# Routing of a mixture-of-experts layer: unpermuted normalised rows, wider rank products, permutation by token tile

**Profiler page.** How to read it: one execution, slowest core, us unless ns; L and a number is a source line. 1 busy time by engine, 2 the same in 40 slices (tenths; PEclk the granted TensorE clock), 3 DMA queues, 4 the chain that set the end, 5 groups by cost and what they waited for, 6 DMA issues and landing times.

```text
span 2419.2 us, 30880 instructions
## 1 busy us (share of the span) xinstructions
PE 2128.5 (88%) x11532; PEld 1339.3 (55%) x11532; DVE 859.8 (36%) x1818; ACT 730.8 (30%) x1392; POOL 27.0 (1%) x31
## 2 busy tenths in 40 slices
PE   7999899999799998888769988999979998898892
PEld 5977766879633333333268776678776333333331
DVE  3566655454720000000075756543565000000002
ACT  2257466342311111111123655635332111111111
POOL 0000000000000000000010000000000000000001
PEclk9999999999799999999979999999979999999996
DMA  7284111115069899999832112121232899999994
GB/s 218 99 277 161 70 36 70 70 70 201 9 267 396 340 413 412 401 413 419 314 105 76 47 70 70 36 70 70 105 139 107 362 380 380 409 412 404 408 410 147
DMA packets 94937, 536.28 MB, mean 222 GB/s; under 512 B 21536, under 2 KB 23968, under 8 KB 69920
## 3 DMA queue, kind: packets, MB, share of 16 engines
q1 hardware_dynamic: 78448, 482.74, 49.9%
q0 software_dynamic: 2928, 29.89, 3.6%
q10 hardware_dynamic: 13440, 22.03, 2.5%
HBM read 510.51 MB, written 45.09 MB: 230 GB/s over the span
## 4 chain that ended last, share of the span: by engine, by line
PE 79%; DVE 10%; ACT 5%; issue 4%; DMA 1%; POOL 1%; ACTq 0%; DVEq 0%; POOLq 0%
PE bank L886 22%; PE bank L900 13%; PE bank L620 9%; PE bank L621 9%; PE bank L622 9%; PE bank L874 3%; PE bank L694 3%; PE bank L729 2%; DVE hid L1715 2%; PE bank L894 2%; ACT sg L1211 2%; ACT wH L1011 1%; PE bank L887 1%; PE bank L743 1%; PE bank L631 1%
## 5 line engine op out<-in xcount | busy, mean ns | idle before, releaser
L886 PE MATMUL bank<-ring,xw 128*64 128x512 f32 x1344 | 589.0, 593 | 4.4 <-DVE xw L1712 4.4
L887 PE MATMUL bank<-ring,xw 128*64 128x512 f32 x1344 | 589.0, 594 | 0.0
L1715 DVE TENSOR_TENSOR hid<-sg,bank 64x512 f32<-64x512 f32 x84 | 58.0, 692 | 931.0 <-ACT sg L1211 930.6
L886 PEld LDWEIGHTS bank<-ring,xw 128*64 128x64 f32 x1344 | 184.3, 137 | 364.7 <-issue 364.7
L900 PE MATMUL bank<-ring,hidT 128*64 128x512 f32 x672 | 334.3, 650 | 25.7 <-issue 25.7
L901 PE MATMUL bank<-ring,hidT 128*64 128x512 f32 x672 | 335.4, 651 | 0.0
L620 PE MATMUL bank<-wH,hH 128*128 128x256 f32 x832 | 240.5, 289 | 11.4 <-DVE hL L1325 5.3
L622 PE MATMUL bank<-wH,hL 128*128 128x256 f32 x832 | 237.3, 285 | 0.0
L621 PE MATMUL bank<-wL,hH 128*128 128x256 f32 x832 | 236.3, 284 | 0.0
L1211 ACT ACTIVATE sg<-bank 64x512 f32<-64x512 f32 x84 | 49.4, 588 | 527.5 <-PE bank L887 527.5
L900 PEld LDWEIGHTS bank<-ring,hidT 128*64 128x64 f32 x672 | 94.9, 150 | 204.2 <-issue 202.8
(11 more groups left out here) (253 smaller groups left out, 2893.8 us busy)
## 6 DMA issues: line engine op xcount, KB each, us to landing
ring<-in_w_exp_gate SPq DMA_DIRECT2D x64, 2048.0 KB, 9.2
ring<-in_w_exp_up SPq DMA_DIRECT2D x64, 2048.0 KB, 14.1
ring<-in_w_exp_down SPq DMA_DIRECT2D x64, 2048.0 KB, 12.2
ring<-in_w_in SPq DMA_DIRECT2D x22, 2048.0 KB, 7.9
ybuf<-ysb ACTq DMA_DIRECT2D x168, 128.0 KB, 8.4
ring<-in_w_out SPq DMA_DIRECT2D x4, 2048.0 KB, 8.0
ring<-in_w_mem_kv SPq DMA_DIRECT2D x2, 2048.0 KB, 12.9
ring<-in_w_up_a SPq DMA_DIRECT2D x2, 2048.0 KB, 30.5
```

The source lines that it names most:

```text
L886: first = pe.matmul(bank[q][0:WIN, :], xw[q][:, k, :], g[:, k, :], start=(k == 0), stop=(k == KT - 1))
L887: last = pe.matmul(bank[q][WIN:P, :], xw[q][:, k, :], u[:, k, :], start=(k == 0), stop=(k == KT - 1))
L1715: dve.tensor_tensor(hid[q][WIN:P, :], sg[q][WIN:P, :], bank[q][WIN:P, :], ALU.mult).then_inc(done, 1)
```

**Starting point.**

- median of three runs: 2422.81 us
- the profiled execution: 2421.09 us
- its span: 2419.2 us
- mean granted TensorE clock: 0.947
- PE busy, share of span: 2128.5 us, 88%
- DVE busy: 859.8 us, 36%
- ACT busy: 730.8 us, 30%
- chain that ended last: PE L874 (permutation): 3%

**Task.**

```python
h2 = rms_norm(x, norm2_g[l])                      # (512, 1024)
experts, weights = hier_route(h2, ...)            # top group of 4, then top 2 of its 8 experts
flat_e = experts.reshape(-1)                      # 1024 (token, expert) pairs
order = jnp.argsort(flat_e)
buf = zeros.at[dest].set(h2[stok])                # rows gathered in order of expert
hid = jax.nn.silu(xb @ w_gate[e]) * (xb @ w_up[e])
y = ybuf[dest] * sw[:, None]                      # x = x + sum over the two experts
```

**Patch.** The rows xnH and xnL keep the feature order of xres, and the permutation reads its 128 weights of a block at a stride of 8 elements. The ranks are formed by wider products, one per distance between token tiles. In the permutation, four banks are filled together: the token tile is the outer loop, the block the inner one. The semaphore of pick is raised for each token tile.

```diff
             pe.wait_ge(sel_ready, l + 1)
-            for t in range(TT):
-                for u in range(t + 1):
-                    mm = pe.matmul(bank[1][:, t * NE:(t + 1) * NE], upper[:] if u == t else ones[:], cand[:, u, :],
-                                   start=(u == 0), stop=(u == t))
+            chosen = cand[:].rearrange("p t e -> p (t e)")
+            pe.matmul(bank[1][:, 0:TT * NE], upper[:], chosen, start=True, stop=False)
+            for u in range(1, TT):
+                pe.matmul(bank[1][:, u * NE:TT * NE], ones[:], chosen[:, 0:(TT - u) * NE], start=False, stop=(u == TT - 1))
...
             for q in range(NQ):
-                pe.wait_ge(pick_ready, NQ * l + q + 1)
-                for k in range(KT):
+                for k0 in range(0, KT, 4):
                     g = cnt_["perm"]
-                    cnt_["perm"] += 1
-                    wait(pe, perm_out, g - 3)
+                    cnt_["perm"] += 4
                     for t in range(TT):
-                        for part in (xnH, xnL):
-                            mm = pe.matmul(bank[4 + g % 4][:, 0:QW], part[:, t, k * P:(k + 1) * P], pick[:, q % 2, t, :],
-                                           start=(t == 0 and part is xnH), stop=(t == TT - 1 and part is xnL))
-                    mm.then_inc(perm_done, 1)
+                        if k0 == 0:
+                            pe.wait_ge(pick_ready, TT * (NQ * l + q) + t + 1)
+                        for k in range(4):
+                            if t == 0:
+                                wait(pe, perm_out, g + k - 3)
+                            for part in (xnH, xnL):
+                                cols = part[:, t, :].rearrange("p (d k) -> p k d", k=KT)[:, k0 + k, :]
+                                mm = pe.matmul(bank[4 + (g + k) % 4][:, 0:QW], cols, pick[:, q % 2, t, :],
+                                               start=(t == 0 and part is xnH), stop=(t == TT - 1 and part is xnL))
+                            if t == TT - 1:
+                                mm.then_inc(perm_done, 1)
...
-                act.activation(xnH[:, t, :].rearrange("p (k d) -> p k d", k=KT), xres[:, t, :].rearrange("p (d k) -> p k d", k=KT),
-                               ACT.Copy, scale=rstd[:, t:t + 1]).then_inc(xn_high, 1)
+                act.activation(xnH[:, t, :], xres[:, t, :], ACT.Copy, scale=rstd[:, t:t + 1]).then_inc(xn_high, 1)
...
-                low, high = (x[:, t, :].rearrange("p (k d) -> p k d", k=KT) for x in (xnL, xnH))
-                ins = dve.scalar_tensor_tensor(out=low, in0=xres[:, t, :].rearrange("p (d k) -> p k d", k=KT),
-                                               scalar=rstd[:, t:t + 1], in1=high.bitcast(F32), op0=ALU.mult, op1=ALU.subtract)
+                ins = dve.scalar_tensor_tensor(out=xnL[:, t, :], in0=xres[:, t, :], scalar=rstd[:, t:t + 1],
+                                               in1=xnH[:, t, :].bitcast(F32), op0=ALU.mult, op1=ALU.subtract)
...
                 for t in range(TT):
-                    ins = dve.scalar_tensor_tensor(out=pick[:, q % 2, t, :], in0=iota[:], scalar=desth[:, 1, t:t + 1],
+                    dve.scalar_tensor_tensor(out=pick[:, q % 2, t, :], in0=iota[:], scalar=desth[:, 1, t:t + 1],
                                                    in1=pick[:, q % 2, t, :].bitcast(F32),
-                                                   op0=ALU.is_equal, op1=ALU.add)
-                ins.then_inc(pick_ready, 1)
-                own(pick_ready)
+                                                   op0=ALU.is_equal, op1=ALU.add).then_inc(pick_ready, 1)
+                    made[pick_ready.name] = made.get(pick_ready.name, 0) + 1
+                dve.wait_ge(pick_ready, made[pick_ready.name])
```

**Outcome.** Run time went up by 1.9%.

The changed kernel takes 2469.68 us (median of 4 runs, 2468.03 to 2472.63) against 2423.04 us before: ratio 1.0194, 95% interval 1.0177 to 1.0212, so 46.6 us slower. The profiled execution has a span of 2466.2 us (before 2419.2), with a mean granted TensorE clock of 0.951 (before 0.947).

A forecast was written before the change was run, and what follows sets the result against it. The prediction took each layer's serial stretch (low rows, ranks, picks, permutation products, last bank emptied) as setting the end. Adding 7.2 us and saving 4.5 gave +2.7 per layer, +5.4 in all, near 2428; it predicted 2431, range 2420 to 2475.

The forecast's parts named there:

- likeliest case: Whole kernel: permutation weight loads stay hidden or nearly so, bank stalls outweigh the savings; forecast 2431 us.
- the product's load may stay hidden at 0.12 us: Permutation on TensorE: strided weight loads may fit within 0.12 us per product; at 0.13 they add 2.6 us per layer.
- heavy case: Permutation on TensorE: weight load doubles with the stride, products come 0.25 us apart, time near 2480 us; chance a quarter.
- VectorE's contiguous xnL operations save 3.25 us per layer: Low rows on VectorE before the permutation: four operations take 4.9 us instead of 8.15, saving 3.25 us per layer.
- The first product needs one pick operation, not four, which saves 1.25 us: Start of the permutation: its first product waits for one pick operation, not four (1.67 us), saving 1.25 us per layer.
- The rank products stay off the path: Before the permutation: rank products end before VectorE's low-row operations and still do so after the change.
- Four banks at once cost 7.2 us per layer: Permutation: ScalarE frees banks about 0.9 us late at seven group borders and the tail, 7.2 us per layer.

**Why the prediction was right in direction and wrong in its likeliest case.**

The kernel became slower, which the prediction gave 0.65, and 2469.7 us lies in its range of 2420 to 2475. Its likeliest case, 2431 us, missed by 39 us. That the time lies in the range is in part luck: the range ended at 2475, below the 2480 that the prediction gave for the case that came true.

**The cause.** The permutation now reads its 128 weights of each row at a step of 32 bytes. A tile's load went from 192 to 338 ns, and the products from 0.122 to 0.243 us apart: 128 of them take 31.05 us instead of 15.56. With the weights contiguous again and all else of the change kept, the kernel took 2434.4 us against 2423.5 before; with the stride kept and the old order of products, 2469.3. With nothing of the changed kernel altered but the step, 8 bytes for 32, it took 2424.7 us (one execution, gathering other features). The products' slowness comes from the stride of the weights.

**The failed step: "the product's load may stay hidden at 0.12 us".** The likeliest case took the slower load as hidden, or the products as at most 0.13 us apart, and left a quarter for a doubling. The products came 0.243 us apart. The rows it looked at were the wrong pair: a plain load of the norm transposes (141 ns) against a strided one of the hidden rows' transposes (213 ns, from 64 partitions). The permutation's own plain load was already recorded at 192 ns, more than the 0.122 us between its products, and at 329 and 338 ns the products came 0.236 and 0.243 us apart: nothing hid the slower loads. Nearer rows were those of the two operations that write these rows, VectorE's xnL and ScalarE's xnH, which read the same data at the same 32-byte step. An operation of VectorE took 2.04 us before and 1.22 once contiguous, one of ScalarE 2.15 and 1.15: factors of 1.7 and 1.9. The prediction's own sum had such a factor for VectorE (8.15 us to 4.9). That was a reason to give the slow load on the third engine more than a quarter.

**The heavy case, "products come 0.25 us apart and the time is near 2480".** Right mechanism, 10 us too dear. From the first product to the end of the last copy, layer 1 took 33.5 us before and 63.0 after, 29.5 more; less 4.55 for the earlier start gives 24.9 us. Layer 2 took 34.6 us before and 63.0 after, 28.4 more; less 4.5 gives 24.0. The stretches between the permutations and behind the last were some 2 us shorter in the profiled execution after the change: 47.0 us of span remain, and 46.6 us between the medians. Of the 10 us, the pace of 0.243 for 0.25 explains 3.6. Another 4 (an estimate) come from the granted clock: before, the first 17 products of layer 1 and 28 of layer 2 ran at 0.50 and came 0.213 us apart, so the kernel before was slower there than 0.12, and the strided products lose nothing at that clock. The shorter stretches are the rest.

**VectorE's contiguous xnL operations save 3.25 us per layer.** They went from 8.15 to 4.87 us, 3.28 less. With an 8-byte step, where weights load as fast as contiguous ones, and one bank at a time (a kernel that gathers other features) this gain and the next together showed: 2413.9 us against 2421.0, 7.2 of the 9 us forecast.

**The first product needs one pick operation, not four, which saves 1.25 us.** The wait from the start of these operations to the first product fell from 1.82 to 0.63 us, 1.19 less. Both gains together started the products 4.55 us earlier, where 4.5 was said. With only this and the wider ranks left the kernel took 2418.6 us against 2421.0, a ratio of 0.9990 (0.9980 to 0.9999).

**The rank products stay off the path.** They end at 616.2 us, VectorE's xnL at 618.6. Before, they ended at 618.8 us; kept narrow, they would have ended some 0.2 us behind the shortened xnL (an estimate from these times; no run has it).

**Four banks at once cost 7.2 us per layer.** The prediction had stalls of 0.9 us at seven borders between groups and at the tail. In the changed kernel this cost isn't there: slow products close a bank every 0.49 us, nearly ScalarE's 0.51, and layer 1 takes 63.04 us from the first product to the end of the last copy with four banks at a time and with one. With contiguous weights it appears as said: 4.80 us for a group that needs 3.84, and 41.19 us for layer 1 with four banks at a time against 34.10 with one, 7.1 us. The kernel with contiguous weights and four banks at a time took 2434.4 us; the estimate for it, 2 x (7.2 - 1.25) over 2423, was 2435. So a term of the likeliest time was sized well and did not apply: the borders cost something only where the loads stay fast, and they didn't.

The Trainium skill, "Advanced Engine Details and Errata", section "SBUF Cachelines", says "Need at least two hits on a cacheline to absorb SRAM access latency", with lines of 16 bytes. The runs of the permutation agree: two weights in 16 bytes load in 195 ns, one in 329, one in every second 16 bytes in 338. The hidden rows' transposes, also one value in 16 bytes, load in 213 ns; no run reads them contiguous, so whether the sentence holds there is not shown. Applied to the 32-byte step of the permutation, the sentence speaks for a slower load; the size, 338 ns against 192, is from the traces.

**What to carry to other kernels.**

Before a layout moves a stride from one engine to another, count how often each reads it: here a step of 32 bytes was taken from 8 element-wise operations per layer (3.3 us on the path) and given to 256 weight loads (29.5 us in layer 1). Compare a load with the gap between the matmuls that use it: here the load was recorded at 192 ns and the gap at 122 ns, and a load of 338 ns showed in every product. A row of another kind of load (213 ns for the hidden rows' transposes) did not carry over. Banks that close together must be emptied together: with four banks for groups of four, each group of contiguous products waited up to 0.96 us for the copies.

**What the runs showed of the hardware.**

- Fp32r weight loads of 128x128 took 192 ns contiguous, 195 at a step of 8 bytes, 329 at 16 and 338 at 32 (medians); products of 256 columns came 0.122, 0.122, 0.236 and 0.243 us apart.
- The strided pace didn't depend on TensorE's clock: 0.24 us per product at a granted clock of 0.50 and of 1.00. Contiguous products came 0.213 us apart at 0.50 (at the start of the products before) and 0.12 at 1.00. So the slow start that the half clock gave the kernel before (17.17 us for the first 128 products of layer 1 and 18.25 in layer 2, 15.56 for the next) is gone with the stride, and the loss is that much smaller.
- VectorE's xnL operations on 1024 elements took 2.04 us each with reads at a step of 32 bytes and 1.22 contiguous, ScalarE's xnH operations 2.15 and 1.15.
- The transposes of the hidden rows load 64 partitions at a 16-byte step in 213 ns, the permutation 128 partitions at the same step in 329. Which of their differences (kind of product, number of partitions, type) makes this wasn't tried.
